# An encoder block on eight cores: no barrier ahead of the up projection, early x tiles, a reordered ScalarE, and up weights read as fp32 in the first pass

**Profile.** The page is one execution under the profiler, slowest core; times in us unless marked ns, Lnnn a source line. Parts: engine busy times, 40 slices in busy tenths (PEclk is TensorE's granted clock), DMA queues, the critical chain, the costliest instruction groups (busy, mean ns, idle before and its releaser), DMA issues.

```text
span 1808.7 us, 38257 instructions; the slowest of 8 cores (1797.4 to 1808.7 us)
## 1 busy us (share of the span) xinstructions
PE 1615.0 (89%) x11678; PEld 1011.7 (56%) x11678; DVE 1149.9 (64%) x2482; ACT 969.2 (54%) x2058; POOL 592.0 (33%) x616
## 2 busy tenths in 40 slices
PE   0599979878989999999876999997889999999997
PEld 0354435435767777777533544443467777777773
DVE  0346756656867777777533587766478777777771
ACT  1256756665644444444415578767656444444440
POOL 5232104001534434443443311220044343443432
PEclk9999999999999999999998999999989999999999
DMA  9996697867979943346443133566655343434311
GB/s 179 195 184 144 138 252 256 276 214 183 161 158 176 258 151 128 130 167 219 124 160 131 55 121 112 174 229 204 234 183 163 133 141 118 142 139 142 128 60 70
DMA packets 107003, 295.29 MB, mean 163 GB/s; under 512 B 9106, under 2 KB 35890, under 8 KB 106548
## 3 DMA queue, kind: packets, MB, share of 16 engines
q0 software_dynamic: 58080, 129.25, 31.3%
q1 hardware_dynamic: 48724, 163.59, 27.3%
HBM read 279.43 MB, written 55.07 MB: 185 GB/s over the span
## 4 chain that ended last, share of the span: by engine, by line
PE 69%; DMA 9%; DVE 9%; issue 7%; ACT 4%; POOL 1%; another core or an unknown queue 1%; DVEq 0%; ACTq 0%; SPq 0%; POOLq 0%
PE ps L1019 29%; PE ps L1035 15%; PE ps L760 6%; PE ps L742 5%; PE ps L894 4%; DMA s_arena<-w_ada 3%; DMA s_arena<-rpbT 3%; DVE s_arena L1509 2%; PE ps L791 2%; DMA s_arena<-w_up 2%; DVE s_arena L1489 2%; PE ps L829 1%; DVE s_arena L1382 1%; DVE s_arena L1374 1%; PE ps L813 1%
## 5 line engine op out<-in xcount | busy, mean ns | idle before, releaser
L1019 PE MATMUL ps<-s_arena 128*128 128x258 bf16 x5632 | 681.5, 274 | 14.2 <-DVEq L688 6.7
L1019 PEld LDWEIGHTS ps<-s_arena 128*128 128x128 bf16 x5632 | 546.2, 98 | 163.0 <-issue 30.1
L1489 DVE SCALAR_TENSOR_TENSOR s_arena<-ps,s_convw,s_arena 128x256 f32<-128x256 f32 x704 | 336.6, 478 | 162.5 <-ACT s_arena L1239 160.1
L1239 ACT ACTIVATE s_arena<-ps,s_convb,s_convw 128x256 f32<-128x256 f32 x352 | 198.7, 564 | 442.4 <-PE ps L1019 442.4
L1652 POOL TENSOR_TENSOR s_arena<-s_arena 128x256 bf16<-128x256 f32 x352 | 255.4, 726 | 516.7 <-ACT s_arena L1251 457.4
L1492 DVE SCALAR_TENSOR_TENSOR s_arena<-ps,s_convw,s_arena 128x256 f32<-128x256 f32 x704 | 340.4, 484 | 74.5 <-DVE s_arena L1489 1.4
L1035 PE MATMUL ps<-s_arena 128*128 128x512 bf16 x1408 | 362.2, 383 | 15.8 <-DVE s_arena L1509 11.8
L1035 PEld LDWEIGHTS ps<-s_arena 128*128 128x128 bf16 x1408 | 135.8, 98 | 136.9 <-issue 39.7
L1565 POOL TENSOR_SCALAR s_arena<-s_arena,s_stat 128x1024 bf16<-128x1024 f32 x37 | 105.1, 2841 | 277.3 <-ACT s_stat L1074 277.3
L1243 ACT ACTIVATE s_arena<-ps,s_convb,s_convw 128x256 f32<-128x256 f32 x352 | 195.9, 556 | 0.0
L1111 ACT ACTIVATE s_arena<-ps 128x360 bf16<-128x360 f32 (+3 forms) x256 | 132.5, 527 | 94.2 <-DVE ps L1357 67.4
(11 more groups left out here) (94 smaller groups left out, 1396.9 us busy)
## 6 DMA issues: line engine op xcount, KB each, us to landing
s_arena<-wup_s POOLq DMA_DIRECT2D x74, 1024.0 KB, 5.9
s_arena<-rpbT SPq DMA_DIRECT2D x64, 640.0 KB, 6.1
s_arena<-xs SPq DMA_DIRECT2D x37, 512.0 KB, 5.6
s_arena<-xp SPq DMA_DIRECT2D x32, 512.0 KB, 7.4
x<-s_arena SPq DMA_DIRECT2D x32, 512.0 KB, 4.2
s_arena<-x SPq DMA_DIRECT2D x32, 512.0 KB, 4.2
s_arena<-w_up POOLq DMA_DIRECT2D x14, 1024.0 KB, 17.0
s_arena<-w_ada POOLq DMA_DIRECT2D x8, 1024.0 KB, 50.3
```

Of the source, the lines that this page charges most:

```text
L1019: ins = pe.matmul(bank(2 * st_ + which)[:, 0:258], lhsT=wup2[n % 5][:, kc, which * 256 + j % 2 * 128: which * 256 + j % 2 * 128 + 128], rh ...
L1239: act.activation(out=cg[st_], in_=bank(2 * st_)[:, 1:257], func=AF.Identity, scale=cw[:, jj, 1:2], bias=convb[:, jj:jj + 1]).then_inc(a_ct ...
L1489: dve.scalar_tensor_tensor(out=buf, in0=bank(2 * st_ + w)[:, 0:256], scalar=cw[:, ch, 0:1], in1=buf, op0=ALU.mult, op1=ALU.add).then_inc(d ...
```

**Old kernel.**

| what | us |
|---|---|
| median of 3 runs | 1810.46 |
| the runs | 1806.38, 1810.46, 1814.28 |
| profiled execution | 1809.72 |
| its span, slowest core (7) | 1808.7 |
| spans of the eight cores | 1797.4 to 1808.7 |
| busy: TensorE, VectorE, ScalarE, GpSimd | 1615.0, 1149.9, 969.2, 592.0 |

**Task.**

```python
def encoder_layer(x, c, ...):
    sh1, sc1, g1, sh2, sc2, g2 = split(silu(c) @ w_ada + b_ada, 6)
    h = rmsnorm(x, norm1_g) * (1 + sc1) + sh1
    q, k, v, u = split(h @ w_in)                       # 1024 -> 4 x 512
    q, k = rmsnorm(q per head), rmsnorm(k per head)    # 8 heads of 64
    a = neighborhood_attention(q, k, v, rpb)           # 8 x 16 window on a 64-wide grid
    p = multiscale_pool(u, w_pool, pool_scale)         # windows 2, 4, 8, 16
    x = x + g1 * (concat(a, p) @ w_out)
    h = rmsnorm(x, norm2_g) * (1 + sc2) + sh2
    gate, val = split(dwconv3(h @ w_up) + conv_b)      # 1024 -> 2 x 2816, 3 taps along the tokens
    return x + g2 * ((silu(gate) * val) @ w_down)      # 2816 -> 1024
```

**Change tried.** The barriers go, and single waits stand in for them. The last pair of tiles is transposed behind the first up unit, the halo tile moves ahead of the last four tiles, and the load of the fifth up block is issued at unit 3. In the tail GpSimd, not ScalarE, scales x1, and ScalarE takes x1's sum after two probability tiles rather than ahead of them. The five x tiles of the second part are loaded at once, two of them into buffers of their own, and `PRO` moves from steps 178, 184, 190, 196, 202 to 181, 186, 191, 196, 201. A memset of the value tiles moves from the start of the second part into the first part's drain. `NCONV` becomes 0: nothing is converted in the slots, so blocks 0 to 3 are now converted in both the first and the second pass, and stored in the second.

```diff
 def out_order(part):
-    return list(range(16)) + [16] * part
+    return list(range(12)) + [16] * part + list(range(12, 16))
 
 
 def out_pairs(part):
-    return [[2 * m, 2 * m + 1] for m in range(8)] + [[16]] * part
+    if part == 0:
+        return [[2 * m, 2 * m + 1] for m in range(8)]
+    return [[2 * m, 2 * m + 1] for m in range(6)] + [[12], [13, 14], [15, 16]]
...
+def tr_banks(part, pr):
+    return (4, 7) if pr == NPAIR[part] - 1 else (0, 1)
+
+
+def tr_before(part, pr):
+    return max((p for p in range(pr) if tr_banks(part, p) == tr_banks(part, pr)), default=None)
...
-NCONV = 4
-CONV_LOAD = (21, 24, 25, 26, 27, 28, 29, 30)
-CONV_STORE = (23, 26, 27, 28, 29, 30, 31, 32)
+NCONV = 0
+CONV_LOAD = ()
+CONV_STORE = ()
...
+        xe = [af32(10 + 4 * i, [1024]) for i in range(2)]
...
-        cg = [af32(165 + i, [256]) for i in range(3)]
+        cg = [af32(166.75 + i, [256]) for i in range(3)]
...
+        PRO = [FUNITS + 5 + 5 * t for t in range(5)]
         x_use = [[0] * 3, [6, 5, 5]]
+
+        def x_tile(part, t):
+            if part == 1 and t in (3, 4):
+                return xe[t - 3], l_xe[t - 3], 16
+            before_t = sum(1 for k in range(t) if k % 3 == t % 3 and not (part == 1 and k in (3, 4)))
+            return xt[t % 3], l_xt[t % 3], 16 * (x_use[part][t % 3] + before_t + 1)
+
         tab_use = [[0] * 3, [11, 11, 10]]
-
-        def stage_barrier(eng, k):
-            eng.drain().then_inc(stage, 1)
-            eng.wait_ge(stage, 4 * k)
...
-                    pe.wait_ge(a_xn2, o0 + m + 1)
+                    if m < 8:
+                        pe.wait_ge(g_xn2, 8 * part + m + 1)
+                    else:
+                        pe.wait_ge(a_xn2, 8 * part + m - 7)
...
-                for n in range(8, NS[part] + 2):
-                    if n < NS[part]:
-                        out_half(n, 0)
-                        out_half(n, 1)
+                for n in range(8, NS[part]):
+                    out_half(n, 0)
+                    out_half(n, 1)
...
-                stage_barrier(pe, 1 + part)
+                transposes2(NS[part] - 2)
...
+                        if i == 0:
+                            pe.wait_ge(d_evac2, r0_ + NPAIR[part] - 1)
+                        if i == 1:
+                            pe.wait_ge(d_x1, o0 + NS[part])
+                        if i == 2:
+                            pe.wait_ge(d_evac2, r0_ + NPAIR[part])
...
                         ins.then_inc(p_up, 1)
+                        if i == 0:
+                            transposes2(NS[part] - 1)
...
                         probs(4 * last.head + 3)
                     if last.qk is not None:
                         head_ln(last.qk)
-                    if tail >= 1:
-                        x1_sum(tail - 1)
+                    if 0 <= tail < 8:
+                        probs(4 * sl.head)
                     if last.head is not None:
                         den_ln(last.head)
                     if last.qk is not None:
                         head_rstd(last.qk)
-                    if tail >= 1:
-                        x1_ln(tail - 1)
                     if last.head is not None:
                         den_exp(last.head)
-                    if tail >= 1:
-                        x1_rstd(tail - 1)
-                    if sl.head is not None:
+                    if sl.head is not None and tail < 0:
                         probs(4 * sl.head)
                     if sl.qk is not None:
                         head_square(sl.qk)
                     if sl.head is not None:
                         probs(4 * sl.head + 1)
                     if tail >= 1:
-                        x1_scale(tail - 1)
+                        x1_sum(tail - 1)
+                        x1_ln(tail - 1)
+                        x1_rstd(tail - 1)
...
-                    x1_scale(n)
+                    M, _, sr = x1_stat(n)
+                    act.wait_ge(a_rstd2, o0 + n + 1)
+                    act.activation(out=xn2[n % 4][0:M, :], in_=x1[n % 8][0:M, :], func=AF.Copy,
+                                   scale=sr).then_inc(a_xn2, 1)
...
-                stage_barrier(act, 1 + part)
...
-                    m = n - 3
-                    if m >= 7:
-                        pr = pair_of(part, m)
-                        if m == 16:
-                            halo_columns()
-                        elif m == OPAIRS[part][pr][-1]:
-                            modulate2(pr, range(8))
-                stage_barrier(dve, 1 + part)
+                    m = n - 2
+                    pr = pair_of(part, m)
+                    if m >= 7 and OPAIRS[part][pr] == [12]:
+                        halo_columns()
+                    elif m >= 7 and m == OPAIRS[part][pr][-1]:
+                        modulate2(pr, range(8))
+                modulate2(NPAIR[part] - 1, range(8))
...
                     if part == 0 and k in PRO:
+                        if k == PRO[0]:
+                            for i in (6, 7):
+                                dve.wait_ge(st_x1[i], 32)
                         modulate(PRO.index(k), 1)
...
+                def keep_xn2(n):
+                    k = 8 + n % 8
+                    pool.wait_ge(a_rstd2, o0 + n + 1)
+                    pool.tensor_scalar(out=xn2[n % 4], in0=x1[n % 8], scalar1=stat[:, k * 2 + 1:k * 2 + 2],
+                                       scalar2=None, op0=ALU.mult).then_inc(g_xn2, 1)
...
-                else:
-                    pool.wait_ge(p_up, FUNITS)
-                    pool.memset(vaug[:, :, :, 64:128], 1.0).then_inc(g_ones, 1)
-                    pool.wait_ge(d_dn, 32)
...
+                    if si >= base[-1] + 1:
+                        keep_xn2(si - base[-1] - 1)
                     if si == base[-1] + 1:
                         pool.wait_ge(p_wp, m0 + 20)
                         pool.wait_ge(g_wo, 8 * (part + 1))
                         load_up(part, 0)
+                keep_xn2(7)
...
-                pool.wait_ge(stage, 4 * (1 + part))
-                load_up(part, 4)
...
+                        if k == 19:
+                            for i in range(2, 6):
+                                pool.wait_ge(st_x1[i], 16 * stx(part, NS[part] - 1, i))
                         pool.tensor_tensor(out=G[:, G_SLOT[k], :], in0=cv[st_], in1=sg[st_],
                                            op=ALU.mult).then_inc(g_G, 1)
+                    if k == 3:
+                        pool.wait_ge(st_x1[0], 16 * stx(part, NS[part] - 1, 0))
+                        load_up(part, 4)
                     if k % 4 == 0 and k // 4 + 4 < NBLK and k >= 4:
                         load_up(part, k // 4 + 4)
+                    if k == 0:
+                        pool.wait_ge(p_out, o0 + NS[part])
                     if k in (0, 2, 3, 6, 10, 11, 14, 18, 19):
                         load_down(part, (0, 2, 3, 6, 10, 11, 14, 18, 19).index(k))
...
                     if part == 0 and k + 1 in PRO:
                         normalise_of(1, PRO.index(k + 1))
+                    if part == 0 and k == FUNITS + 8:
+                        pool.memset(vaug[:, :, :, 64:128], 1.0).then_inc(g_ones, 1)
...
-                for t in pre[2 * part:-3]:
-                    sp.wait_ge(g_xn, n0 + t + 1)
-                    load_xt(part, t + 3)
-                for t in pre[-3:]:
-                    if t + 3 < NT[part]:
-                        sp.wait_ge(g_xn, n0 + t + 1)
+                for t in pre:
+                    if t + 3 > 4 * part:
+                        sp.wait_ge(g_xn, n0 + (t if part == 0 or t > 2 else 2) + 1)
                         load_xt(part, t + 3)
...
-                stage_barrier(sp, 1 + part)
+                sp.wait_ge(p_PV, s0 + NUNIT)
...
                     if part == 0 and k == 150:
-                        for t in range(3):
+                        for t in range(5):
                             load_xt(1, t)
-                    if part == 0 and k + 1 in PRO[0:2]:
-                        t = PRO.index(k + 1) + 3
-                        sp.wait_ge(g_xn, NT[0] + t - 2)
-                        load_xt(1, t)
```

More of the change, by code:

```diff
@@ L575, in hbuf, with pT2 @@
             return w[:, :, 0:64 * n].rearrange("p k (h r x) -> p k h r x", h=4, x=16)
-        def pT2(pr, kc):
-            b = tr_banks(pr)[kc // 4]
+        def pT2(part, pr, kc):
+            b = tr_banks(part, pr)[kc // 4]
             return bank(b).bitcast(BF16).rearrange("p (k t) -> p k t", k=4)[:, kc % 4, :]
@@ L592, in build_nc @@
         d_setup = sem("d_setup")
-        stage = sem("stage_done")
         l_win = [sem("l_win0"), sem("l_win1")]
         l_wpool = sem("l_wpool")
+        l_xe = [sem("l_xe%d" % i) for i in range(2)]
         l_mpool = sem("l_mpool")
@@ L641, in build_nc @@
         d_x1 = sem("d_x1")
+        g_xn2 = sem("g_xn2")
         d_hcat = sem("d_hcat")
@@ L682, in build_nc, with stx @@
         wup_use = [[0] * 5, [9, 9, 9, 9, 8]]
```

(52 more changed lines are left out.)

**Outcome.** Run time went down by 0.85%.

The changed kernel takes 1798.25 us (median of 5 runs) beside 1810.71 us, a ratio of 0.9915 with a 95% interval of 0.9898 to 0.9931: faster by 12.5 us, or a little under 1%. One of the five runs, of 1989.42 us, fell into a slower state in which the cores of one die were granted a lower clock, and the ratio leaves it out. The profiled execution took 1796.49 us, its slowest core 1795.2 us. The landmarks are the first attention scores, the first output projection (where the tail begins), the ninth (where the tail's heads are done), the first up unit and the first down step.

What follows compares the result with a forecast made beforehand. TensorE was taken to set the pace almost everywhere, with the DMA engines full from the end of attention on. The terms -7 - 6 - 12 - 3 - 7 + 15 sum to -20 us, giving 1790 us, range 1770 to 1812 us.

Steps and rivals of the forecast that it cites:

- The slots: First part's projection, TensorE busy 87.45 of 100 us: without the converting loads and stores, 7 us less.
- The tails: Last eight attention slots: later requests for residual rows and scaling on GpSimd save 3 us per part, 6 us in all.
- The barriers: At both barriers: an up unit before the last transposes saves 12 us, a clock that stays up 3 us more.
- The DMA engines: From the end of attention on: five up-block loads change from copied to converted, adding 15 us, all on the path.
- The drain: First part's drain: early x tiles, further from the residual additions, save 7 us, half of TensorE's 14.2 us idle.
- The other side: First pass: extra stores keep DMA engines full, costing 30 us or more; about 1820 us; chance of slower 0.12.

**Why the prediction was right, and where its steps were wrong.**

The forecast of 1790 us, faster, with a range of 1770 to 1812 us, held: the kernel went from 1810.71 to 1798.25 us. That the total came near is in part luck. Its terms summed to -20 us; the tails and the drain gave 14 us less than forecast, the slots and the ways to the up units some 9 us more.

Stretches are given below as medians of eight cores. The way is the stretch from the ninth output projection, where the tail ends, to the first up unit; the pass goes from there to the first down step; the edge is both together.

**The main cause.** The time fell because the conversion of four up blocks left the attention slots of the first part, which made them 10.2 us shorter, and because the edge of the second part became 9.7 us shorter; in the first part the tail and the edge became 6.4 us longer and took a third of the two gains back. Taking the conversion out of the old kernel, and nothing else, shortened the slots by 10.7 us at no cost in the first pass (69.6 us after 70.2).

The two halves of the change do not add up. From the first attention scores to the end the old kernel took 1657.2 us. With only the conversion taken out of the slots it took 1646.3 us, with every other edit but that one 1645.9 us, and with both 1644.0 us. Each half alone won about 11 us, and both together 13 us (one execution of each kernel). Most of the difference is lost in the first pass: 70.2 us in the old kernel, 69.6 us with the first half alone, 76.7 us with the second alone, 82.7 us with both.

**The slots: forecast -7 us, measured -10.2 us.** The forecast was that TensorE would be busier in the slots without the converting loads and stores. The mechanism was right: it idled 9.8 us in the slots in place of 17.7. In the first part VectorE had waited 14.8 us between 100 and 400 us for tables of the position bias, whose landings took up to 23.5 us; after the change it waited 0.5 us, and the longest landing took 12.5 us (who waited, for what: us in total, times, longest; before, then after, core 7):

```profile
DVE ps L1357 <- DMA s_arena<-rpbT: 14.8, 3, 8.2
```

```profile
DVE ps L1374 <- DMA s_arena<-rpbT: 0.5, 1, 0.5
```

With the conversion alone taken out of the old kernel, VectorE did not wait for them at all on that core. The tables are issued by SyncE and the conversions by GpSimd. The Trainium skill, "Trainium Kernel Development and Optimization", section Key Constraints, says that DMAs of the SyncE, ScalarE and GpSimd queues run on the same 16 engines; the trace agrees, as the tables sped up when the other queue's loads went. The forecast scaled TensorE's work by its share of busy time in the second part's slots (94.6%), and that was a fair gauge: the first part's slots reached 93%. It was small because it priced one window of 100 us, and the slots take 181 us.

**The tails: forecast -6 us, measured +3.1 and -0.9 us.** Asking for the residual rows later on ScalarE, and scaling them on GpSimd, was to save 3 us in each part. This step failed. It read 13 us of idle time off a window of 75 us, of which the first 16 us were still slots; and it charged nothing for TensorE's clock, which is what took the gain back. These are the first part's tail before (core 7), and after on core 7 and on core 2 (columns: window and its length, busy us and instructions of TensorE, its weight loads, VectorE, ScalarE and GpSimd, granted clock, DMA share, GB/s):

```profile
329.00:388.60 59.60, 49.34 (x299) 23.08 (x300) 38.63 (x73) 40.53 (x81) 0.00 (x0) 0.97 0.69 232
```

```profile
317.10:379.40 62.30, 53.84 (x299) 24.23 (x300) 39.07 (x73) 35.79 (x74) 20.79 (x8) 0.89 0.69 210
```

```profile
317.40:375.00 57.60, 49.25 (x298) 23.07 (x299) 39.07 (x74) 35.53 (x74) 20.81 (x8) 0.97 0.80 228
```

On core 2, where the granted clock stayed at 0.97, the new order made the tail 2.0 us shorter than before. On core 7 the same matmuls took 4.6 us more at 0.89. The scaling on GpSimd, 2.84 us for a tile, is not the difference: TensorE waited 5.0 us for such tiles on both cores. The tails of the changed kernel had clocks of 0.87 to 0.97, those of the old one 0.95 to 1.00; why the new order met lower clocks stays open. With the scaling given back to ScalarE, and its new order kept, the tails took 60.2 and 58.2 us in place of 62.6 and 59.2, and where the clock was 0.97 in the first part 56.7 us in place of 57.6; so the scaling on GpSimd costs about 1 us. The whole then took 0.9857 of the kernel before in place of 0.9915.

**The barriers: forecast -15 us.** An up unit ahead of the last transposes was to save 12 us at the two barriers, and a steadier clock 3 us. The two ways shrank by 20.8 us, more than forecast, but that was no gain of 20 us, and the barriers were not most of it. With the barriers put back, the last transposes ahead of them and the fifth block's load behind them, and all else kept, the second part's edge grew by only 3.4 us of its 9.7; the first part's edge stayed nearly the same (119.4 and 118.8 us). What the first part's units win by starting earlier they lose in waits for their blocks. The other 6.3 us of the second part belong to the rest of the change. The chains of waits suggest the order of the halo tile and the last pair, which no run separates: before, 6.6 us of VectorE's work stood behind the last output projection,

```profile
1310.86 4.86 DVE s_arena L1382 x15
1315.72 1.50 DVE s_arena L1391 x8
1317.22 0.03 issue
1317.25 0.02 DVEq L1395
1317.27 0.05 issue
1317.32 0.24 DVE s_arena L1396
```

and after the change the first up unit waits for one pair's work of 2.65 us, with the last pair's transposes behind that unit:

```profile
1301.25 2.65 DVE s_arena L1399 x8
1303.90 0.14 issue
1304.03 2.97 PE ps L1039 x16
1307.00 0.87 PE ps L932 x8
```

**The DMA engines: forecast +15 us, measured +12.5 us in the first pass.** The size was near, the account was not. The forecast charged 3.1 us for each of five converted blocks and held the barrier's gain to be separate. (Its 6.6 us for a converted block left out the share of 1.11 that its 3.5 us for a copied one takes in; with it the block costs 7.3 us and the term is 19 us.) In fact both draw on the same spare time of the DMA engines: in the old kernel their share was 0.75 on the way to the first up unit, and 1.03 with the extra conversions (core 7). With the barrier in place the extra conversions cost the pass nothing. With the conversions back in the slots, and the barrier gone, the pass still took 76.7 us, 6.5 us more than before. With every up block copied from other bf16 data, and no up weight converted, it took 69.8 us, TensorE waited for no block, and the whole took 1771.9 us. So some 13 us of the first pass come from converted blocks, nearly all as idle time of TensorE (15.1 us in place of 2.4).

A part of that seems to come from the tail. GpSimd issues the converting loads and scales the tiles in one order of instructions: it began to ask for three blocks 5.6 us behind the ninth output projection, and 0.2 us behind it when ScalarE did the scaling; the pass was 3.3 us shorter then. No run moves the loads alone. The Trainium skill, "DMA: Bandwidth & Descriptors", section SWDGE vs HWDGE vs iDMA, says that a load that changes the type must be issued from GpSimd; all converting loads of this trace are in GpSimd's queue, so here they can only be made earlier by taking other work off that engine or placing it behind them.

**The drain: forecast -7 us, measured -1.0 us.** Early x tiles, placed further from the residual additions, were to halve the 14.2 us that TensorE idled there. They were loaded earlier, but they were not what the drain waited for. TensorE's transposes wait for tiles that GpSimd normalises behind two residual additions, before and after (6.1 and 4.0 us in all on core 7), and the memset that moved into the drain took 2.82 us of GpSimd as well. With the memset placed behind the last tile the drain was 1.0 us shorter; the rest stays as it was.

**The other side.** The prediction's way to a slower kernel was that the extra stores of the second pass over w_up keep the DMA engines full, at 30 us. The first pass lost less than half of that, and the stores cost nothing that shows: from the first down step to the last up unit the time did not move (383.0 and 382.9 us).

**What to carry to other kernels.**

When a barrier goes in front of a stage, look at what the DMA engines did while the compute engines stood still: if the next stage's loads were using that time, the earlier start comes back as waits for them, and the sum of the two stretches, not either alone, tells the gain. Work that is moved to an idle engine is also put in front of all that this engine issues; a tile scaled 1.7 us slower on GpSimd delayed three loads by about 5 us ahead of a stage that the DMA engines set. An average share of DMA use does not price a transfer: the conversion of the same four blocks cost 10 us in the slots and nothing where it ran in a stretch whose DMA share had been 0.75. And a stretch is compared at the same granted clock before a step of it is blamed: the tail's gain of 2 us was there, under a lower clock.

**What the runs showed of the hardware that was not expected.**

In the first up units the rate that the trace shows differed with what the DMA engines moved: 160 to 173 GB/s with the engines full (shares of 1.08 to 1.12), where most loads convert fp32 to bf16, and 217 GB/s at a share of 0.87 in the same units when the up blocks were plain copies and only the down weights converted. The trace counts a block at its 1 MB of bf16 in both cases, though a converted one reads 2 MB, and 7652 of 10886 packets were under 2 KB in the one and 337 of 4137 in the other; no run separates these from the conversion. In the changed kernel a converted block of 1 MB took 27.2 us from issue to landing (median of 22, several under way at once), a copied one 7.1 us (median of 66, most of them in stages where the engines were less busy).

In one execution of the changed kernel the first part's tail took 57.6 us on two cores and 60.7 to 63.4 us on the other six, with a granted clock of 0.97 on the two and 0.87 to 0.92 on the six.
